# A pair's last down unit multiplied as plain float, ring halves side by side, and residual rows stored from ScalarE's queue

### Which function is being tuned?

```python
xf = rmsnorm(x, norm2_w).reshape(B * L, D)            # D = 2048
g_logits = xf @ w_rg + b_rg                           # 4 groups, top 1
e_logits = xf @ w_re + b_re                           # 4 experts a group, top 2
...
for e in range(N_EXPERTS):                            # 16
    hdn = jax.nn.silu(xf @ w_g[e]) * (xf @ w_u[e])    # 2048 -> 512
    out = out + gates[:, e:e + 1] * (hdn @ w_d[e])    # 512 -> 2048
```

### What does the change do?

Four things change, all else is as before.

1. In a pair's second expert, the second down unit (13 in the loop, 11 in the last pair) is multiplied as plain float: PE reads the raw weights in their slot and the unsplit hidden rows `hf`, 8 matmuls for 24. It waits for the slot's transfer in place of `w_rest`.
2. ACT and DVE leave out the split of that unit. The counters of splits go by 22 a pair for 24; `halves_made` numbers them.
3. The projections' ring puts a chunk's raw half and rounded half side by side, so chunk n uses exactly the slot n % 4 of the experts, and the first four expert units are loaded one per finished chunk, in the order 0, 1, 2, 3, where slots 0 and 2 went together two chunks ahead of the end and 1 and 3 together after it.
4. The stores of the residual rows go from SP's queue to ACT's, behind the root of the variance.

```diff
+        def halves_made(p, q, c):
+            return p(22, 2 * q + c + 1 if q < 13 else 2 * q + c - 1)
...
-        raw = [ringf[:, b * CWORDS:(b + 1) * CWORDS].rearrange("p (k n) -> p k n", k=KD) for b in range(4)]
-        low_ = [rounded(f"low{b}", "ring", b * CWORDS, CWORDS) for b in range(4)]
-        high_ = [rounded(f"high{b}", "ring", (4 + b) * CWORDS, CWORDS) for b in range(4)]
+        raw = [ringf[:, 2 * b * CWORDS:(2 * b + 1) * CWORDS].rearrange("p (k n) -> p k n", k=KD) for b in range(4)]
+        low_ = [rounded(f"low{b}", "ring", 2 * b * CWORDS, CWORDS) for b in range(4)]
+        high_ = [rounded(f"high{b}", "ring", (2 * b + 1) * CWORDS, CWORDS) for b in range(4)]
...
-            for b in (0, 2, 1, 3):
-                sp.wait_ge(groups_done, G_MOE - 2 if b % 2 == 0 else G_MOE)
-                if b == 2:
-                    sp.wait_ge(t_split, G_MOE - 1)
+            assert G_MOE % 4 == 0
+            for b in range(4):
+                sp.wait_ge(groups_done, G_MOE - 3 + b)
                 sp.dma_start(unit_view(b, b), expert_unit(slice(0, 1), b)).then_inc(slot_full[b], 16)
             sp.wait_ge(x2_t, KD)
             sp.dma_start(unit_view(4, 0), expert_unit(slice(1, 2), 0)).then_inc(slot_full[4], 16)
-            sp.wait_ge(x2_ready, KD)
-            for i, (t, n) in enumerate(UT):
-                sp.dma_start(x_rows[t:t + n, :], xtok[0:n, i, :]).then_inc(x2_stored, 16)
             sp.wait_ge(var2, 1)
             sp.wait_ge(x2_stored, 16 * 3)
...
                 pe.wait_ge(h_act, p(2, e + 2))
                 for u in range(2):
+                    if e == 1 and u == 1:
+                        b = (s + u) % SLOTS_W
+                        pe.wait_ge(slot_full[b], p(32, ((s + u) // SLOTS_W + LOADS_MOE[b] + 1) * 16))
+                        for c in range(2):
+                            k = 2 * u + c
+                            for b in range(4):
+                                last = pe.matmul(bank[b][0:CAP, 0:DE], hf[:, k * CAP:(k + 1) * CAP],
+                                                 half(w_raw[(s + u) % SLOTS_W], c)[:, b, :], start=False, stop=(k == KE - 1))
+                            if c == 0:
+                                last.then_inc(halves_used, 1)
+                        last.then_inc(groups_done, 1)
+                        continue
...
             act.activation(small[:, 12:15], small[:, 12:15], ACT.Sqrt).then_inc(std2, 1)
+            for i, (t, n) in enumerate(UT):
+                act.dma_start(x_rows[t:t + n, :], xtok[0:n, i, :]).then_inc(x2_stored, 16)
             act.wait_ge(rstd_ready, 1)
...
-                    split_unit(p, 13, 13)
...
-                    split_unit(p, 11, 11)
...
-                    rest_unit(p, 13, 13)
...
-                    rest_unit(p, 11, 11)
```

More of the change, by code:

```diff
@@ L569, in _ @@
                     sp.wait_ge(groups_done, n - 3)
-                dst = ringf[:, n % 4 * CWORDS:(n % 4 + 1) * CWORDS]
+                dst = ringf[:, 2 * (n % 4) * CWORDS:(2 * (n % 4) + 1) * CWORDS]
                 short = N_PR <= n < N_MG and (n - N_PR) % 5 == 4
@@ L953, in gate_up @@
                 for f in range(2):
-                    pe.wait_ge(w_rest, p(24, 2 * q + f + 1))
+                    pe.wait_ge(w_rest, halves_made(p, q, f))
                     w_hi, w_lo = w_high[(2 * q + f) % 4], half(w_low[s % SLOTS_W], f)
@@ L977, in down @@
                 for u in range(2):
+                    if e == 1 and u == 1:
[10 more added lines that the diff above has]
+                        continue
                     for c in range(2):
-                        pe.wait_ge(w_rest, p(24, 2 * (s + u) + c + 1))
+                        pe.wait_ge(w_rest, halves_made(p, s + u, c))
                         k = 2 * u + c
@@ L1848, in rest_half @@
             def rest_half(p, s, q, c):
-                v.wait_ge(w_split, p(24, 2 * q + c + 1))
+                v.wait_ge(w_split, halves_made(p, q, c))
                 v.tensor_tensor(half(w_low[s % SLOTS_W], c), half(w_raw[s % SLOTS_W], c),
```

### What does the profiler show before the change?

The page is one execution under the profiler, slowest core; times in us unless marked ns, Lnnn a source line. Parts: engine busy times, 40 slices in busy tenths (PEclk is TensorE's granted clock), DMA queues, the critical chain, the costliest instruction groups (busy, mean ns, idle before and its releaser), DMA issues.

```text
span 1881.9 us, 27806 instructions
## 1 busy us (share of the span) xinstructions
PE 1793.1 (95%) x11523; PEld 1598.9 (85%) x11523; DVE 1216.7 (65%) x1424; ACT 999.6 (53%) x995; POOL 275.8 (15%) x201
## 2 busy tenths in 40 slices
PE   6999999999999999999999999999899999999993
PEld 6999999999999999999999999999566666666661
DVE  5764634637655555664344355444799999999994
ACT  5334645644434433454234333433788888888872
POOL 4001011000000000000000000000225343533441
PEclk9999999999999999999999999999999999999997
DMA  8555555545555555545556676546999999999973
GB/s 211 158 157 133 157 144 137 159 113 137 142 150 144 139 143 150 153 132 169 167 160 175 162 216 168 157 135 236 369 413 409 413 401 413 416 401 410 413 311 112
DMA packets 382044, 417.93 MB, mean 222 GB/s; under 512 B 15561, under 2 KB 362533, under 8 KB 366739
## 3 DMA queue, kind: packets, MB, share of 16 engines
q1 hardware_dynamic: 372841, 392.78, 63.4%
q0 software_dynamic: 7472, 17.78, 3.4%
q10 hardware_dynamic: 1632, 5.91, 1.0%
HBM read 406.67 MB, written 17.72 MB: 226 GB/s over the span
## 4 chain that ended last, share of the span: by engine, by line
PE 76%; DVE 14%; issue 7%; ACT 2%; DMA 1%; SPq 0%; DVEq 0%; ACTq 0%; POOLq 0%
PE bank L673 17%; PE bank L675 17%; PE bank L674 17%; DVE w_low L1850 8%; PE bank L737 3%; PE bank L837 2%; PE bank L836 2%; PE bank L838 2%; PE bank L985 2%; PE bank L987 2%; PE bank L986 2%; DVE HB L1881 2%; PE bank L958 2%; PE bank L959 1%; ACT w_high L1290 1%
## 5 line engine op out<-in xcount | busy, mean ns | idle before, releaser
L1431 DVE TENSOR_TENSOR low<-ring,high 128x2048 fp32r<-128x2048 f32 x172 | 394.1, 2291 | 540.1 <-ACT high L1064 539.9
L673 PE MATMUL bank<-x_high,high 128*128 128x288 f32 (+1 forms) x2160 | 651.7, 302 | 0.0
L675 PE MATMUL bank<-x_high,low 128*128 128x288 f32 (+1 forms) x2160 | 642.6, 297 | 0.0
L1064 ACT ACTIVATE high<-ring 128x2048 fp32r<-128x2048 f32 x172 | 329.1, 1913 | 517.2 <-DMA ring<-in_w_in 315.2
L674 PE MATMUL bank<-x_low,high 128*128 128x288 f32 (+1 forms) x1904 | 564.2, 296 | 0.0
L673 PEld LDWEIGHTS bank<-x_high,high 128*128 128x128 f32 x2160 | 406.2, 188 | 4.7 <-issue 2.7
L675 PEld LDWEIGHTS bank<-x_high,low 128*128 128x128 f32 x2160 | 405.8, 188 | 0.0
L674 PEld LDWEIGHTS bank<-x_low,high 128*128 128x128 f32 x1904 | 357.9, 188 | 1.3
L1850 DVE TENSOR_TENSOR w_low<-ring,w_high 128x2048 fp32r<-128x2048 f32 x128 | 286.3, 2282 | 6.1 <-ACT w_high L1290 6.0
L1290 ACT ACTIVATE w_high<-ring 128x2048 fp32r<-128x2048 f32 x128 | 241.0, 1917 | 27.9 <-PE bank L987 25.3
L958 PE MATMUL bank<-w_high,xs 128*128 128x512 f32 x512 | 209.4, 409 | 27.8 <-DVE w_low L1850 14.2
(11 more groups left out here) (372 smaller groups left out, 2335.9 us busy)
## 6 DMA issues: line engine op xcount, KB each, us to landing
ring<-in_w_in SPq DMA_DIRECT2D x120, 1024.0 KB, 5.6
ring<-in_w_exp_up SPq DMA_DIRECT2D x32, 2048.0 KB, 15.7
ring<-in_w_exp_down SPq DMA_DIRECT2D x30, 2048.0 KB, 14.3
OG<-in_w_exp_gate SPq DMA_DIRECT2D x15, 2048.0 KB, 17.5
XG<-in_w_exp_gate SPq DMA_DIRECT2D x15, 2048.0 KB, 15.9
ring<-in_w_proj_rnn SPq DMA_DIRECT2D x20, 1024.0 KB, 5.9
ring<-in_w_proj_mlstm SPq DMA_DIRECT2D x16, 1024.0 KB, 6.0
ring<-in_w_out SPq DMA_DIRECT2D x16, 1024.0 KB, 6.0
```

What stands on the lines that cost most here:

```text
L673: pe.matmul(dst, hi[:, k, :], rhs_high(k), start=(k == 0), stop=False)
L675: last = pe.matmul(dst, lo[:, k, :], rhs_high(k), start=False, stop=(k == KD - 1))
L1064: act.activation(high[n % 4], raw[n % 4], ACT.Copy).then_inc(t_split, 1)
L1431: v.tensor_tensor(low[n % 4], raw[n % 4], high[n % 4].bitcast(F32), ALU.subtract).then_inc(t_rest, 1)
```

### What were the times without the change?

| | |
|---|---|
| median of three executions | 1885.41 us |
| the profiled execution | 1883.84 us |
| its span, first to last instruction | 1881.9 us |
| PE, DVE, ACT, POOL busy in the span | 95%, 65%, 53%, 15% |
| DVE's rests of expert weights (L1850, 128) | 286.3 us |
| ACT's rounded copies of expert weights (L1290, 128) | 241.0 us |
| chain that ended last, by engine | PE 76%, DVE 14%, issue 7%, ACT 2%, DMA 1% |

### What did the forecast say?

It took PE's strand up to the second expert's results scaling, with DVE's work behind it, as the bound. 8 x 1.36 = 10.9 us on the profiled 1883.84 gave 1894.7; adding 1.57 gave median 1896 us, range 1890 to 1905.

### Did it help?

Slower: a run takes 0.6% more time than it did.

| | before | after |
|---|---|---|
| median, four executions each | 1885.49 us | 1896.17 us (1895.46 to 1898.58) |
| ratio | | 1.006, 95% interval 1.0048 to 1.0072 |
| the profiled execution, its span | 1883.84, 1881.9 us | 1896.65, 1895.1 us |
| a pair of experts in the loop | 64.24 us | 65.76 us |
| DVE, ACT busy in the span | 65%, 53% | 62%, 51% |

What follows compares the result with a forecast made beforehand.

Steps and rivals of the forecast that it cites:

- PE's strand ends last at the scaling of the results, by half a microsecond: Second expert, hidden rows to results' scaling: PE's 48 matmuls end after DVE's five rests; DVE waits 0.48 us for PE.
- The splits are worth nothing: Second expert's unit 13: DVE's two dropped rests, 4.4 us a pair, become idle time and gain nothing by themselves.
- The raw unit costs 1.36 us: Unit 13 on PE: 16 plain instructions at 0.43, 6.88 us, replace 24 rounded products, 5.52 us; +1.36 us a pair.
- The sum, 10.9: Whole kernel: eight pairs at 1.36 us each add 10.9 us.
- the estimate from it, 1.84 a pair: Raw unit on PE: four passes at 0.230 make 7.36 us, +1.84 a pair, 14.7 in eight; not used in the sum.
- Nothing wins it back up to the next hidden rows: Behind the scaling, no queue has room; DVE's only gap is 0.7 us for ACT; a pair takes 65.6 us.
- Transfers gain room: Expert loop: slots come free later, so the loads' landing lag, 10 us early and 19 at the end, grows less.
- Last pair: the same again: Last pair's unit 11 follows unit 10 without a pause: +1.36 us; DVE's dropped rests there free nothing.
- Ring layout and stores: 0: Ahead of the expert loop: first four loads one per group, and residual stores on ACT's queue, each worth 0.
- Rival 1: DVE bounds the loop and its lost rests count: 1884 us, no change, chance 0.10; or 1854 us, chance 0.07.
- its price for the other case: If DVE's lost rests count, pairs fall toward 59.8 us until transfers at share 1.00 stop the loop: 1884 us.

Runs made afterwards that it cites:

- experiment 1: The kernel before with only unit 13 (11 in the last pair) raw and unsplit; ring layout, load order and stores as before: 1897.12 us, ratio 1.006.
- experiment 2: The kernel before with only the ring halves side by side, new first-load order and residual stores on ACT's queue: 1884.88 us, ratio 0.9999.
- experiment 3: The change with unit 13 multiplied by 24 rounded matmuls again, still unsplit, reading unit 11's leftover copies: 1884.9 us, ratio 1.0.
- experiment 4: The change with unit 13's splits put back as unused work that PE waits for, product still raw: 1897.09 us, ratio 1.0065.
- experiment 10: The change with only half of each pair's raw unit loaded (1 MB for 2) and multiplied twice: 1897.01 us, ratio 1.0061.
- experiment 11: The kernel of experiment 7 with the last pair's unit 11 split and multiplied by 24 rounded matmuls, as before: 1884.16 us, ratio 0.9994.
- experiment 7: The change with ACT copying unit 15 without waiting for unit 13, and DVE making unit 15's rests ahead of the scaling: 1886.03 us, ratio 1.0002.
- experiment 8: The change with both second-expert down units raw and unsplit, 14 and 15 copied without waiting, their rests ahead of the scaling: 1886.23 us, ratio 1.0005.
- experiment 9: The kernel of experiment 7 with only half of each pair's raw unit loaded and multiplied twice: 1878.52 us, ratio 0.9965.

### Why the prediction held, and where it was off

- *PE's strand ends last at the scaling of the results, by half a microsecond.* Right. Experiments 1 to 4 vary PE's and DVE's part of it apart, and only PE's moves the time.
- *The splits are worth nothing.* Right, with the reasons given: unit 14's second rest ended 10.1 us behind the hidden rows, as worked out ahead, DVE then stood 2.78 us (2 to 3 were named), and ahead of unit 14 it waited for ACT.
- *The raw unit costs 1.36 us.* The mechanism held, the term was too small: the scaling moved by 1.49 and a pair grew by 1.52. The 0.43 a instruction was right (7.08 us less the last one's 0.59 is 15 steps of 0.433). The first step, from the last rounded matmul to the first raw one, is 0.32 where the sum has 0.43, so the 16 steps make 6.81 us for 6.88. What the sum left out is the end: the scaling follows the start of the last plain instruction by 0.63 us (1609.42 to 1610.05), that of the last rounded one by 0.43 before (1602.62 to 1603.05). Less 0.07 and plus 0.20 make the 0.13 by which 1.49 exceeds 1.36; eight pairs make 1.0 to 1.3 us of it. The sum, 10.9, still met the medians' 10.7, and that is in part luck: with the measured terms it would be some 12, experiments 1 and 4, with the same raw unit, lie 11.8 above the kernel before, the two traces of the change and the kernel before are 13.2 apart, and single executions scatter by 3 to 4 us for each kernel.
- The Trainium skill (FP8 and Floating Point Precision, TensorE Precision Notes) gives four passes to true FP32. Measured are 2 x 0.433 = 0.87 us a product, 3.8 times the rounded 0.230, so the trace nearly agrees; the estimate from it, 1.84 a pair, was too high, and the row of the trace nearer.
- *Nothing wins it back up to the next hidden rows.* Right, the period took the whole shift. The reading behind it was off: DVE's other gap, 0.66 us before and 0.67 after, does not stand up to those hidden rows but behind them (1625.16 in the kernel before), and there is no gap up to them.
- *Transfers gain room.* Right: 12.1 us to landing at the end for 19.0, and halving one load changes nothing (experiment 10).
- *Last pair: the same again.* Right, 13.25 - 11.74 = 1.51. The lower clock level that experiment 11 shows touches both traces alike: unit 10 takes 6.87 us before and 6.90 after.
- *Ring layout and stores: 0.* Right (experiment 2). The three issues take 1.32 us, where 1.7 was reckoned, and put off ACT's scaling by 0.94.
- *Rival 1* was wrong on DVE, and its price for the other case was right: where the order lets DVE use its freed time (experiments 7, 8 and 11), the transfers stop the loop, and the time ends at 1884 to 1886 us, not 30 us lower. The end did not come about quite as the rival had it, since the last load held nothing (experiment 7).

What stays open: which of PE's and ACT's waits is the last that holds the 63.2 us of experiment 9. No run took the wait of unit 14's copy for unit 12 away by itself.

### What carries over to other kernels?

Work taken from the busiest engine is worth only what the next instruction behind it on that engine can start earlier: look at what that instruction waits for, here another engine's strand half a microsecond longer. Before trading work between engines, follow both strands to the point where they meet; a trade that shortens the shorter one and lengthens the longer is a loss, however large the busy shares say the gain is. And ask what bounds next: with the order mended, the transfers stood less than 1 us a pair behind (65.0 us in experiment 7 for 65.76).

### What did the runs show of the hardware?

- A transfer share near 1 says little of whether transfers bind. The change ran at share 0.99 and 398 GB/s, and with a unit's load halved at 0.98 and 384, with the same time. Experiment 7, which does wait for transfers, reached 417 GB/s at 1.01, and the kernel before, which waits for them 2.7 us in 380, 413 GB/s at 1.01 too (experiment 7's row first):

```profile
1598.00:1663.00 65.00, 60.97 (x266) 40.64 (x265) 58.10 (x45) 50.14 (x39) 23.50 (x6) 1.00 1.01 417
```

```profile
1598.00:1662.00 64.00, 59.16 (x272) 41.40 (x271) 62.72 (x47) 53.41 (x41) 25.88 (x6) 1.00 1.01 413
```

ACT's waits (none, 2.7 and 37 us in the change, the kernel before and experiment 7) told the three apart, and the landing times at the end (12, 19 and 21 us) told the change from the other two. From 1420 to 1800 us the kernel before moved 408 GB/s and experiment 7 409, so even before the change the loop drew nearly all that it gets from transfers, and a quicker order of DVE's work had little to win (experiments 7, 8 and 11).

- On PE the passage between rounded and plain products costs something at both ends: 0.32 us into the raw unit, 0.52 us from its last instruction to the next rounded one and 0.34 to the one behind, where steps of 0.23 and 0.43 are usual inside each kind. The change of unit is not what costs it: in the kernel before, with rounded matmuls on both sides, the same three steps are 0.23 to 0.24 each.
